# Hybrid decoder step: the fourth sample's keys and values moved into the output and up projections, the up projection's last column block taken later from weights read twice

**Profiler page.** One profiled execution on the slowest core, in us unless ns is written; L12 is line 12 of the kernel. 1 busy time (PEld: TensorE's weight loads), 2 busy tenths in 40 slices (PEclk: granted clock), 3 DMA queues, 4 the chain that ended last, 5 costly groups with the idle time before them and its releaser, 6 DMA issues.

```text
span 1348.6 us, 18315 instructions; the slowest of 8 cores (1331.1 to 1348.6 us)
## 1 busy us (share of the span) xinstructions
PE 1019.5 (76%) x6114; PEld 518.8 (38%) x6152; DVE 885.3 (66%) x1258; ACT 546.9 (41%) x1115; POOL 352.6 (26%) x344
## 2 busy tenths in 40 slices
PE   2558886334354776765776688899999999999998
PEld 0224443222122333433433234455555555444443
DVE  2796778688645899887997056666666666622322
ACT  1335655243133665654765133344444444311111
POOL 4123334256633464543653210000011000000000
PEclk9679998555586887986987789899999999999999
DMA  8645765201288999999999949323334421023231
GB/s 158 188 163 158 219 203 182 51 27 37 67 179 150 232 246 244 250 248 256 212 257 222 185 104 273 149 51 59 56 55 80 86 39 33 17 95 125 98 122 48
DMA packets 61394, 189.59 MB, mean 141 GB/s; under 512 B 10436, under 2 KB 21444, under 8 KB 52600
## 3 DMA queue, kind: packets, MB, share of 16 engines
q0 software_dynamic: 27072, 124.79, 41.8%
q1 hardware_dynamic: 34232, 63.63, 14.9%
HBM read 216.49 MB, written 29.62 MB: 182 GB/s over the span
## 4 chain that ended last, share of the span: by engine, by line
PE 42%; DVE 21%; DMA 12%; issue 10%; POOL 6%; SPq 4%; POOLq 2%; ACT 2%; DVEq 0%; ACTq 0%
PE opx L1587 12%; PE fpa L1509 6%; PE opx L1514 6%; PE opx L1509 6%; PE optr L1514 6%; DVE s_kt L129 5%; DVE s_sc L130 4%; DMA s_kt<-cache_k,s_idx 3%; DMA s_vb<-cache_v,s_idx 3%; PE opx L1434 3%; DMA kt_early<-cache_k,s_idx 2%; POOLq L73 2%; DMA raw_cs<-c_re 2%; DMA oxt<-xp 2%; POOL s_kt L113 1%
## 5 line engine op out<-in xcount | busy, mean ns | idle before, releaser
L1215 ACT ACTIVATE eE<-psS 128x512 bf16<-128x512 f32 (+3 forms) x320 | 153.2, 533 | 100.1 <-PE psS L1154 66.2
L1587 PE MATMUL opx<-wdb,mT 128*128 128x512 bf16 (+1 forms) x733 | 162.0, 381 | 3.9 <-DVE mT L1554 3.1
L1148 PE MATMUL psS<-qkT 64*128 64x512 bf16 (+3 forms) x320 | 64.0, 391 | 73.7 <-ACT eE L1215 50.3
L129 DVE TENSOR_TENSOR s_kt<-s_kt,s_qbc 128x2048 f32<-128x2048 f32 x48 | 109.6, 2284 | 4.2 <-DMA s_kt<-cache_k,s_idx 3.8
L120 POOL DMA_INDIRECT s_vb<-cache_v,s_idx x64 | 84.5, 1320 | 102.2 <-PE s_pso L1126 75.1
L130 DVE TENSOR_REDUCE s_sc<-s_kt 128x32 f32<-128x2048 f32 x48 | 109.7, 2286 | 1.7
L1126 PE MATMUL s_pso<-s_vb,s_pdz 128*16 128x512 bf16 x256 | 86.0, 472 | 31.7 <-DMA s_vb<-cache_v,s_idx 20.5
L1587 PEld LDWEIGHTS opx<-wdb,mT 128*128 128x128 bf16 (+1 forms) x748 | 72.8, 98 | 93.0 <-issue 5.5
L1166 PE MATMUL psO<-vA,eE 128*128 128x129 bf16 x1088 | 103.7, 241 | 0.5
L113 POOL DMA_INDIRECT s_kt<-cache_k,s_idx x48 | 71.4, 1488 | 110.0 <-DVE s_sc L130 85.4
L1166 PEld LDWEIGHTS psO<-vA,eE 128*128 128x128 bf16 x1088 | 73.8, 107 | 51.1 <-issue 50.7
(11 more groups left out here) (281 smaller groups left out, 1824.6 us busy)
## 6 DMA issues: line engine op xcount, KB each, us to landing
wup<-w_up POOLq DMA_DIRECT2D x22, 512.0 KB, 7.8
xt<-xp SPq DMA_DIRECT2D x16, 512.0 KB, 5.5
oxt<-xp SPq DMA_DIRECT2D x16, 512.0 KB, 8.4
xscr<-oxt SPq DMA_DIRECT2D x16, 512.0 KB, 7.5
dxt<-xscr SPq DMA_DIRECT2D x16, 512.0 KB, 3.3
o_yp<-dxt SPq DMA_DIRECT2D x16, 512.0 KB, 2.6
wdb<-w_down POOLq DMA_DIRECT2D x22, 256.0 KB, 10.8
winb<-w_in POOLq DMA_DIRECT2D x4, 1024.0 KB, 14.5
```

What stands on the lines that cost most here:

```text
L129: g.dve.tensor_tensor(out=kt[:], in0=kt[:], in1=qb[:].unsqueeze(1).to_broadcast([128, 4, 512]), op=ALU.mult)._wait_ge(g.k_kt[T % 4], 16 * ...
L1215: act.activation(out=eE[i % 4][:, qlo:512], in_=psS[i % 3][:, qlo:512], func=AF.Exp, scale=0.125)._wait_ge(s_qk, i + 1).then_inc(s_ex, 1)
L1587: m = pe.matmul(px[i % 2][:n, hf, :], lhsT=mT[:, fc, c0:c0 + n], rhs=wdb[:, fc, hf * 512:(hf + 1) * 512], start=(fc == 0), stop=(fc == NFC ...
```

**Starting point.**

| what | value |
|---|---|
| median of the 3 runs | 1347.75 us |
| the profiled execution's own time | 1350.53 us |
| its span, slowest core (2) | 1348.6 us (cores 1331.1 to 1348.6) |
| busy, share of the span: PE / DVE / ACT / POOL | 76% / 66% / 41% / 26% |
| chain that ended last | PE 42%, DVE 21%, DMA 12%, issue 10%, POOL 6% |
| DMA moved | 189.59 MB; HBM read 216.49 MB |

**Task.**

```
hn   = rmsnorm(x);  q, k, v, u = split(hn @ w_in)
A    = differential attention: 4 heads, two softmax maps per head, o = (softmax1 - lam * softmax2) @ v, rmsnorm per head
B    = complex diagonal state space model on u (scan over the sequence), + D u, gelu, gated unit
x    = x + concat(A, B) @ w_o
h    = rmsnorm(x) @ w_up;  a, g = h[:2816], h[2816:]
c    = causal depthwise convolution of width 3 over a
x    = x + (silu(c) * g) @ w_down;  y = rmsnorm(x)
```

**Modification.**

1. State stage: sample 0's 16 value pieces are fetched and multiplied here. Four lie ahead of the loop, then two in each of the turns 2 to 7. The exponentials are now used without being normalised first; the four matmuls of a piece write to four blocks of 32 PSUM partitions (`tile_position`), and the sum over these and the normalisation come once per sample. The loop is rewritten with it: two of DVE's tiles lie in PSUM, the skip term is two more matmuls of TensorE with diagonal matrices (built by 32 instructions of ACT), POOL has two instructions per turn in place of four, ACT one more (a sign), and DVE's skip instruction is gone.
2. Attention stage: only samples 1 and 2 are left, 32 key and 32 value pieces, laid over steps 0 to 150. Exponentials are taken for two pieces at a time.
3. Output projection: sample 3's key pieces 48 to 52 are worked on by DVE after tiles 1, 4, 7, 10 and 13. The sample rows are left out. Residual rows 0 to 3 now wait for 48 value pieces (`v_done`), rows 4 and 5 for the last sums of the prompt.
4. Up projection: key pieces 53 to 63 over steps 0 to 27, the product on POOL and the sum on DVE, three buffers; value pieces 48 to 63 over steps 3 to 34, two buffers; from step 35 on the fourth sample's end, the sample rows' output projection, RMSNorm and transpose, up to step 52. The first seven slabs go through four token blocks only (56 steps); then slabs 7 to 10 with all five, and between them the first seven slabs' fifth block, for which these slabs are read a second time (third weight buffer). There are still 110 steps. a has three PSUM banks in place of four.
5. Down projection: its first tile no longer waits for the last product of the up projection.

The core of the diff:

```diff
+def pe_value(g, T, bufs):
+    pe, jj = g.pe, T % 16
+    pe.wait_ge(g.v_in[T % 4], 16 * (T // 4 + 1))
+    for t4 in range(4):
+        m = pe.matmul(g.pso[32 * t4:32 * t4 + 8, :], lhsT=g.pE[:, 4 * jj + t4, :], rhs=bufs[T % 4][:, t4, :], start=(jj == 0), stop=(jj == 15), tile_position=(0, 32 * t4))
+    m.then_inc(g.v_done, 1)
...
         def pool_turn(n):
...
+            op.up(pool.tensor_tensor(out=hb[j][:, 0:2, 2:258], in0=g_[j][:], in1=bc, op=ALU.mult))
+            pool.tensor_tensor(out=hb[j][:, 2:4, 2:258], in0=g_[j][:], in1=bs_, op=ALU.mult).then_inc(s_h, 1)
...
+                if 2 <= n < 8:
+                    pe_value(g, 2 * n, vE), pe_value(g, 2 * n + 1, vE)
...
+                if 1 <= n < 7:
+                    pool_gather_v(g, 2 * n + 2, vE), pool_gather_v(g, 2 * n + 3, vE)
...
+class Late:
+    K_WO = {48: 1, 49: 4, 50: 7, 51: 10, 52: 13}
+    K_UP = {T: 2 + 5 * (T - 53) // 2 for T in range(53, 64)}
+    X_UP = {1: (48, 53), 10: (53, 57), 20: (57, 61), 28: (61, 64)}
+    V_UP = dict(zip(range(48, 64), (3, 5, 7, 9, 11, 13, 15, 17, 19, 22, 24, 26, 28, 30, 32, 34)))
+    C0 = 35
+    SLABS_A = 7
...
+    def gather_k(self, T):
+        g.pool.wait_ge(g.k_red, T - 3 if T < 57 else T - 2)
...
+    def gather_v(self, T):
+        g.pool.wait_ge(g.v_done, T - 1)
...
+        K_AT = {T: (T - 16) * 150 // 32 for T in range(16, 48)}
+        X_AT = {T: K_AT[T | 1] + 3 for T in range(16, 48, 2)}
+        V_AT = {T: X_AT[T & 62] + 1 + T % 2 for T in range(16, 48)}
...
+        def late_key(T, by_pool):
...
+            if by_pool:
+                dve.wait_ge(s_pp, T - 52)
+            else:
...
+                dve.tensor_tensor(out=kt[:], in0=kt[:], in1=late.qbc[:].unsqueeze(1).to_broadcast([128, 4, 512]), op=ALU.mult)
...
+            dve.reduce_sum(out=sc[:, jj * 4:(jj + 1) * 4, :], in_=kt[:].rearrange("p t (a d) -> p t a d", d=64), axis=AX.X).then_inc(g.k_red, 1)
+        def late_multiply(T):
...
+            pool.tensor_tensor(out=kt[:], in0=kt[:], in1=late.qbc[:].unsqueeze(1).to_broadcast([128, 4, 512]), op=ALU.mult)._wait_ge(g.k_kt[T % 4], 16 * (T // 4 + 1)).then_inc(s_pp, 1)
...
-            sp.wait_ge(g.k_red, 64)
+            sp.wait_ge(g.v_done, 48)
             for i in range(NX):
+                if i == 4:
+                    sp.wait_ge(g.sums_out, 48)
                 load(i)
...
+    rest, again = list(range(WA, 11)), list(range(WA))
+    SLABS = [(w, range(4)) for w in range(WA)]
+    for i, w in enumerate(rest):
+        SLABS.append((w, range(5)))
+        lo, hi = (len(again) * (i + j) // len(rest) for j in (0, 1))
+        SLABS += [(w_, (4,)) for w_ in again[lo:hi]]
...
+        def pool_mix():
+            late.gather_k(52)
+            pool.wait_ge(g.k_red, 52)
+            pool_slab(0), pool_slab(1)
+            late.gather_k(53)
+            pool.wait_ge(s_px, 16)
+            for T in (54, 55, 56):
+                late.gather_k(T)
+            for T in (48, 49):
+                late.gather_v(T)
+        def pool_up():
+            for x in range(len(STEPS)):
+                if x:
+                    pool.wait_ge(s_pg, x)
+                for T, x_ in late.K_UP.items():
+                    if x == max(x_ - 2, 0):
+                        late.multiply(T)
+                    if x == x_ + 1 and 57 <= T + 3 < 64:
+                        late.gather_k(T + 3)
+                for T, x_ in late.V_UP.items():
+                    if x == x_ + 1 and T + 2 < 64:
+                        late.gather_v(T + 2)
+                late.pool(x - late.C0)
...
+                if x >= 3:
+                    pe.wait_ge(s_tap, x - 2)
...
+                for T in [T for T, x_ in late.V_UP.items() if x_ == x]:
+                    late.value(T)
+                pe_late(x - late.C0)
```

More of the change, by code:

```diff
@@ L771, in pe_out @@
[L771 to L779 removed]
+            both = u8[:, n].rearrange("p a b -> p (a b)")
@@ L894, in pe_all @@
             pe_within()
+            pe.wait_ge(g.s_sx, 1)
+            pe.wait_ge(g.s_pso0, 1)
+            for T in range(4):
+                pe_value(g, T, vE)
             for n in range(16):
@@ L937, in pool_all @@
             pool_load()
+            pool.wait_ge(s_us, 80)
+            for T in range(4):
+                pool_gather_v(g, T, vE)
             for n in range(16):
@@ new lines, in attn_stage, with pe_mix_bank, pe_samples @@
+        mixed = {"turns": 0, "sums": 0, "picks": 0}
+        def pe_mix_bank(what):
+            if mixed["turns"]:
+                pe.wait_ge(s_mx, mixed["turns"])
+            if mixed["sums"]:
+                pe.wait_ge(s_rz, mixed["sums"])
+            if mixed["picks"]:
+                pe.wait_ge(s_acc, mixed["picks"])
+            mixed[what] += 1
+        def pe_samples(m):
+            for T in at_(V_AT, m):
+                pe.wait_ge(s_sx, exps_by(T))
+                if T % 16 == 0:
+                    pe.wait_ge(s_va, T // 16)
+                pe_value(g, T, vb_)
+            for s_ in ends(m, 1):
+                pe_mix_bank("sums")
+                pe.wait_ge(s_z, s_ + 1)
+                pe.matmul(pz[:, 0:8], lhsT=g.ones_f[:, :], rhs=zz[:, 0, :], start=True, stop=True).then_inc(s_pz, 1)
+            for s_ in ends(m, 3):
+                pe_mix_bank("picks")
+                pe.wait_ge(s_va, s_ + 1)
+                pe.wait_ge(s_w, s_ + 1)
+                for h in range(4):
+                    a = pe.matmul(pmx[0:NSC, h * 128:(h + 1) * 128], lhsT=pick[:, s_, h, :], rhs=vall[:, h * 128:(h + 1) * 128], start=True, stop=True)
+                a.then_inc(s_pk, 1)
@@ new lines, in late_pe @@
+        def late_pe(k):
+            if k == 2:
+                pe.wait_ge(s_va, 4)
+                pe.wait_ge(s_z, 4)
+                pe.matmul(pso[:, 0:8], lhsT=g.ones_f[:, :], rhs=zz[:, 0, :], start=True, stop=True).then_inc(s_pz, 1)
+            elif k == 4:
+                pe.wait_ge(s_rz, 4)
+                pe.wait_ge(s_w, 4)
+                for h in range(4):
+                    a = pe.matmul(pso[0:NSC, h * 128:(h + 1) * 128], lhsT=pick[:, 3, h, :], rhs=late.vall[:, h * 128:(h + 1) * 128], start=True, stop=True)
+                a.then_inc(s_pk, 1)
+            elif k == 9:
+                pe.wait_ge(s_ob, 17)
+                pe.wait_ge(s_acc, 4)
+                for qt in range(4):
+                    t = pe.transpose(out=late.psb[:, NSC * qt:NSC * qt + NSC], in_=late.sob[:, qt, :], identity=idb[:NSC, :NSC])
+                t.then_inc(s_tp, 1)
```

633 lines of the change are left out of this document (383 added, 250 removed).

**Forecast.** The prediction took DMA to bound the attention stage, with DVE next, DVE the state stage and TensorE the projections. Its terms, -11 - 117 + 0 + 32 = -96 us, took 1350.5 to 1254.5, hence 1252 at the median; range 1224 to 1298.

**After the run.** New time over old: 0.963, so faster.

The changed kernel takes 1299.11 us (median of 4 runs, 1291.23 to 1299.86) against 1348.18 us of the kernel before in the same session (median of 4, 1344.96 to 1349.29): a ratio of 0.963, 95% interval 0.959 to 0.967. It is 49 us faster, where 96 were forecast. In some executions the cores of one die (0 to 3 or 4 to 7) are granted a lower clock than the others and take some per cent longer; times and ratios of whole kernels leave these executions out, and where only such a one was traced (experiments 2 and 9), the cores of the other die are read.

A forecast was written before the change was run, and what follows sets the result against it.

The forecast's parts named there:

- rival A: Attention stage: held by coupling of ACT and TensorE, not DMA; 296 us, -72 in place of -117, time 1297; chance 0.13.
- rival B: Up projection: held by late pieces, 5.3 us a step over 28, +70 in place of +24, time 1298; chance 0.12.
- State stage, -11: Scan loop: turns with value pairs 6.3 us, later turns 4.3; -11 us in sum, bounds -16 and +8.
- A value group, 0.6 us: TensorE: a value piece's four matmuls in four column blocks take 0.6 us, between 0.27 and 1.02.
- Attention, -117: Attention stage: largest engine load, DMA's 218 us, divided by 0.87 gives 250 of 368 us; -117, bounds -143 and -70.
- Output projection, 0: Output projection: waits go, DVE's work takes their place, stage stays 81 us; 0, bounds -5 and +12.
- Up projection, +32: Up projection: DMA binds steps 0 to 27 (+24), further TensorE work and slab readings add; +32, bounds +18 and +65.

The follow-up runs named there:

- Experiment 2: Changed kernel with DVE's product and sum of key pieces 16 to 47 on 16 columns of 512: attention 233.0 to 235.6 us on cores 0 to 3.
- experiment 9: Changed kernel with the up projection's key and value fetches at one sixteenth of their bytes: up projection 327.0 to 329.7 us on cores 4 to 7.
- Experiment 8: Changed kernel with DVE's five late key pieces on 16 columns, one matmul of four per late value group: output projection 72.2 us, up projection 346.5.
- Experiment 1: Changed kernel with fetches of key pieces 20 to 51 and value pieces 20 to 47 at one sixteenth of their bytes: attention 274.7 us.
- experiment 5: Changed kernel with the attention group's tail spread over later steps and GpSimd's root ahead of the fetches: attention 250.4 us, ratio 0.950 to the kernel before.
- experiment 6: Changed kernel with ACT's parameter exponentials behind step 2 and sample 0's sums at step 4: attention 8.1 us longer, ratio 0.961 to the kernel before.
- experiment 12: Against experiments 5 and 6 combined with earlier value fetches: DVE's first two attention key pieces ahead of its parameters; 1277.07 us, ratio 0.945 to the kernel before.

**Why the prediction was right, and where it was wrong.**

The direction was right and the time 47 us too low; the measured median lies 1 us above the range. The range's upper end had a slip in it: the terms' upper bounds (+8, -70, +12, +65) taken half way give 1307 us, not the 1285 that the prediction writes. That rivals A and B stood at 1297 and 1298 is chance, as neither A's 296 us of attention nor B's +70 of up projection came. By its own steps:

- **State stage, -11.** Measured -8.1 in the loop, -0.9 behind it and +1.9 ahead of it, within the bounds. Its parts: turns without pieces took 3.7 to 4.0 us (4.3 taken), those with pairs 6.9 on average and up to 10.5 (6.3 taken), as the timeline of the scan's first instruction shows (turns 2, 4, 5 and 9 to 11; seven turns lie between 275.35 and 323.63):

```profile
275.35 0.70 DVE L761 TENSOR_TENSOR pT<-pb,etc 128x512 f32<-128x512 f32 x1
...
285.40 0.70 DVE L761 TENSOR_TENSOR pT<-pb,etc 128x512 f32<-128x512 f32 x1 [3.02 <-PE pb L747]
295.87 0.70 DVE L761 TENSOR_TENSOR pT<-pb,etc 128x512 f32<-128x512 f32 x1 [7.08 <-PE pb L747]
...
323.63 0.70 DVE L761 TENSOR_TENSOR pT<-pb,etc 128x512 f32<-128x512 f32 x1 [4.39 <-PE pb L747]
327.66 0.70 DVE L761 TENSOR_TENSOR pT<-pb,etc 128x512 f32<-128x512 f32 x1 [0.64 <-PE pb L747]
331.38 0.70 DVE L761 TENSOR_TENSOR pT<-pb,etc 128x512 f32<-128x512 f32 x1 [0.33 <-PE pb L747]
```

  The start of the scan came 22.3 us after DVE's first phase instruction in place of 19.9 (fourth of eight cores again). The four fetches issued just ahead of it are a candidate, but kernels with the same stage gave 20.2 to 24.2, so it stays open.
- **A value group, 0.6 us.** It took 0.39 us at the higher level of the clock and 0.60 at the lower, where four matmuls of the old form took 1.02; leaving three of them out changed nothing. They do run together. Experiment 8 kept the column tile, so it doesn't tell whether cutting TensorE into columns costs time around a group; the change's trace does. On core 6, where no piece is late and the clock is at its higher level, the last full-width matmul before a group and the first behind it start 0.59 us apart, against 0.17 within a row of eight, so a group costs 0.42 us in all. Four plain matmuls of 512 columns follow each other every 0.21 to 0.22 (kernel before, at 764.17), so a switch to column blocks and back can cost some 0.2 us at most, an estimate from these figures. The Trainium skill (TensorEngine Tiling (Array Packing), Key Properties) has a change of the tiling mode drain TensorE; the trace leaves room for a drain of that size, and the upper half of 0.27 to 1.02, for which the prediction took the rule to speak, did not come.
- **Attention, -117: the step that failed.** "The largest of DMA, DVE, ACT and TensorE, divided by 0.87" took DMA as the largest. Experiment 1 shows DMA to be worth nothing here, and 2, 5, 6 and 12 that DVE's list is: busy some 204 us between 417 and 690 (193.3 and 10.8 above) and waiting for most of the rest, 26.4 of it for the root on GpSimd. I had read DVE 87% busy beside a full DMA as a measure of how closely lists interlock; here it was 75% (205 of 273). And the rows of the kernel before spoke against DMA as the limit of the first 324 us already: DVE waited 3.8 us there for key pieces, TensorE 4.2 for value pieces, while DVE waited 17.1 for the root (419 to 743 us). It was the fetches that waited, for buffers that DVE and TensorE had still to use (page of the kernel before):

```profile
L120 POOL DMA_INDIRECT s_vb<-cache_v,s_idx x64 | 84.5, 1320 | 102.2 <-PE s_pso L1126 75.1
...
L113 POOL DMA_INDIRECT s_kt<-cache_k,s_idx x48 | 71.4, 1488 | 110.0 <-DVE s_sc L130 85.4
```

  A DMA share of 1.00 thus did not show that anyone waited for DMA. That DVE's list set those 324 us before the change as well fits these rows, but no experiment was made on the kernel before, and why its share fell from 87% to 75% is not shown. The stage kept 273 us, between the forecast's 250 and rival A's 296; A named coupling, but of ACT and TensorE. Experiment 2 puts those two alone at 235.
- **Output projection, 0: also failed.** DVE's busy time was forecast as 77 us (81 with the first tile) and measured as 75.5. The error was "the waits go and DVE takes their place": that set the stage equal to a busy time. Without the five pieces it is 72.2 us, 5 less than before, and the 22.8 us of DVE's work add 21.7. They stand between the scaling of one tile and the addition of the next, with TensorE two tiles ahead at most, and hardly anything covers them. The upper bound of +12 was 5 short.
- **Up projection, +32: right in size, and in mechanism as far as tried.** Measured +34.5. Small fetches take 17 of it away (landings), 17 stay, which fits the 18 of TensorE's own work but was not taken apart. The DMA share was 0.71 and 0.83 where above 0.8 was forecast. GpSimd's product took 4.55 us where 5.1 was taken. No slab was waited for.
- **The sum.** -11 - 117 + 0 + 32 = -96; measured -7.1 - 91.5 + 16.6 + 34.5 = -47.5. The two failed steps make 42 us of the difference.

**What to carry to other kernels.**

A resource that is busy all the time need not be waited for: look first at who waits for it. When it is relieved, the stage does not fall to the next busy time: take the list of the next engine with all its waits, and ask of each wait what it hangs on; here it was worth 23 us on four of the cores, and 9 to 18 on the others, to move a group's tail apart and GpSimd's square root ahead of its fetches. An engine that already stands in every tile's chain can take extra work nearly one for one, as DVE did in the output projection (21.7 us for 22.8), though it is idle a fifth of the time. Before work is moved from DVE to GpSimd, look at what DVE does meanwhile: here its instructions with two inputs in SBUF lost 19.6 us for 11.4 us taken away.

**What the runs showed of the hardware.**

A DVE instruction of 1.28 us with two inputs in SBUF took 9.03 us beside two GpSimd products of 128x2048, and two of 0.35 us took 4.5 each beside one product each; in the up projection the taps, with one of their inputs in PSUM, kept their 0.65 us beside a product, and the sums, with one input in SBUF, their 2.28. Four matmuls of 512 columns in four column blocks took 0.39 us together, and 0.42 us of TensorE's time between full-width ones, all at the higher level of its clock. In the state stage, where the change moved one input of DVE's additions to PSUM, they took 0.43 us also beside GpSimd, against up to 0.94 before. A wait of 3.6 us on TensorE was followed by eight matmuls at the lower level of its clock, one of 1.5 us was not.
